# Where the feed-forward weights are cast: all 24 pieces beside the first eight query blocks of a dense attention

**Profiler page.** How to read it: one execution, slowest core, us unless ns; L and a number is a source line. 1 busy time by engine, 2 the same in 40 slices (tenths; PEclk the granted TensorE clock), 3 DMA queues, 4 the chain that set the end, 5 groups by cost and what they waited for, 6 DMA issues and landing times.

```text
span 2592.7 us, 48632 instructions; the slowest of 8 cores (2569.7 to 2592.7 us)
## 1 busy us (share of the span) xinstructions
PE 2444.5 (94%) x16485; PEld 1211.4 (47%) x16696; DVE 1507.4 (58%) x1862; ACT 1388.7 (54%) x1819; POOL 242.5 (9%) x403
## 2 busy tenths in 40 slices
PE   6899999998999999889977999999999999999998
PEld 2444444444554555445533444444444444444443
DVE  6666655556988987778863445344444534444442
ACT  3455558886998977779954333333334233333321
POOL 1000011110000000000000102112010111201120
PEclk9999999999999999989988999999999999999999
DMA  9766365555321313340014325234342433423241
GB/s 205 194 149 138 101 156 108 108 129 135 54 50 30 59 26 66 63 122 26 14 29 178 113 72 155 82 122 128 101 118 78 150 86 122 124 90 113 74 142 61
DMA packets 150935, 263.79 MB, mean 102 GB/s; under 512 B 60464, under 2 KB 101424, under 8 KB 148656
## 3 DMA queue, kind: packets, MB, share of 16 engines
q1 hardware_dynamic: 110272, 140.59, 19.8%
q0 software_dynamic: 40432, 120.09, 19.5%
HBM read 240.18 MB, written 65.54 MB: 118 GB/s over the span
## 4 chain that ended last, share of the span: by engine, by line
PE 76%; issue 8%; DVE 5%; DMA 5%; ACT 5%; SPq 1%; DVEq 0%; POOL 0%; ACTq 0%; POOLq 0%
PE psum L1017 12%; PE psum L993 11%; PE psum L1002 10%; PE psum L621 7%; PE psum L901 4%; PE psum L771 4%; PE psum L646 3%; DVE arena L1542 3%; ACT arena L1193 3%; PE psum L924 2%; PE psum L969 2%; PE psum L736 2%; PE psum L651 2%; PE psum L740 2%; PE psum L744 2%
## 5 line engine op out<-in xcount | busy, mean ns | idle before, releaser
L1193 ACT ACTIVATE arena<-psum 128x1024 bf16<-128x1024 f32 x512 | 520.0, 1023 | 49.2 <-PE psum L745 22.5
L1542 DVE TENSOR_TENSOR arena<-arena 128x1024 f32<-128x1024 f32 x416 | 476.1, 1216 | 64.9 <-ACT arena L1193 64.9
L771 PE MATMUL psum<-arena 64*128 64x512 bf16 x2016 | 400.7, 379 | 0.0
L1295 ACT ACTIVATE arena<-psum 128x512 f32<-128x512 f32 x176 | 105.0, 596 | 461.5 <-PE psum L993 461.3
L993 PE MATMUL psum<-arena 128*128 128x512 bf16 x1382 | 329.0, 379 | 2.8 <-ACT arena L1278 1.5
L1002 PE MATMUL psum<-arena 128*128 128x512 bf16 x1363 | 326.8, 379 | 2.4
L1017 PE MATMUL psum<-arena 128*128 128x512 bf16 x1365 | 312.0, 379 | 1.8
L1634 DVE SCALAR_TENSOR_TENSOR arena<-arena,psum 128x512 f32<-128x512 f32 x176 | 121.0, 687 | 324.5 <-ACT arena L1295 322.8
L621 PE MATMUL psum<-arena 128*128 128x512 bf16 x944 | 217.9, 386 | 5.7 <-DMA arena<-w_in 3.0
L736 PE MATMUL psum<-arena 64*128 64x512 bf16 x512 | 193.8, 379 | 30.8 <-ACT arena L1193 26.8
L1217 ACT ACTIVATE arena<-arena 128x1024 bf16<-128x1024 f32 x96 | 101.0, 1052 | 212.7 <-DVE arena L1618 118.0
(11 more groups left out here) (159 smaller groups left out, 3394.4 us busy)
## 6 DMA issues: line engine op xcount, KB each, us to landing
arena<-wg_bf POOLq DMA_DIRECT2D x176, 256.0 KB, 3.0
arena<-wu_bf POOLq DMA_DIRECT2D x176, 256.0 KB, 3.0
arena<-x SPq DMA_DIRECT2D x64, 512.0 KB, 7.9
out<-arena SPq DMA_DIRECT2D x32, 512.0 KB, 2.9
lat_d<-arena SPq DMA_DIRECT2D x8, 1024.0 KB, 9.3
arena<-wd_bf SPq DMA_DIRECT2D x1, 5632.0 KB, 22.5
wg_bf<-w_gate POOLq DMA_DIRECT2D x7, 768.0 KB, 11.7
wu_bf<-w_up POOLq DMA_DIRECT2D x7, 768.0 KB, 11.1
```

Source lines behind the costliest of these rows:

```text
L771: ins = e.matmul(out=ps[6 + i], lhsT=vtok[rows, kt, i * 128:(i + 1) * 128], rhs=PT5[G % 3][rows, t, i * 512:(i + 1) * 512], start=(kt == 0 ...
L1193: e.activation(out=PT5[G % 3][:, kt % 2, :], in_=psum[:, SLOT_OF[q, kt] % 3 * 1024:SLOT_OF[q, kt] % 3 * 1024 + 1024], func=AF.Exp, scale=S ...
L1542: e.tensor_tensor(out=own, in0=own, in1=P_, op=ALU.add).then_inc(sem("ad"), 1)
```

**Starting point.**

| what | us |
|---|---|
| median of 3 runs (lowest, highest) | 2593.44 (2592.13, 2598.27) |
| the profiled execution: its own time | 2594.38 |
| its span on core 2, the slowest | 2592.7 |
| TensorE busy (94%) | 2444.5 |
| VectorE busy (58%) | 1507.4 |
| ScalarE busy (54%) | 1388.7 |

**Reference program.**

```python
D_MODEL, BATCH, SEQ = 1024, 8, 4096
B_HEADS, B_NOPE, B_ROPE, B_V = 4, 128, 64, 128
D_FF = -(-8 * D_MODEL // (3 * 256)) * 256          # 2816
...
o_a = dilated_attention(qa.reshape(hs_a), ka.reshape(hs_a), va.reshape(hs_a), positions)
...
q_b = jnp.concatenate([q_nope, q_pe], axis=-1)
k_b = jnp.concatenate([k_nope, k_pe], axis=-1)
o_b = dense_attention(q_b, k_b, v_b, (B_NOPE + B_ROPE) ** -0.5).reshape(B, S, B_WIDTH)
mixed = jnp.concatenate([rms_norm(o_a, gout_a[l]), rms_norm(o_b, gout_b[l])], axis=-1)
x = x + mixed @ w_out[l]
... # cross-attention into the memory tokens with w_mq, w_mkv, w_mo
hf = rms_norm(x, norm_ffn[l])
x = x + (jax.nn.silu(hf @ w_gate[l]) * (hf @ w_up[l])) @ w_down[l]
return rms_norm(x, norm_final)
```

**Modification.** Three pieces are issued in each of the blocks 0 to 7, at steps 0, 5 and 10, and none in blocks 8 to 11. The pieces, their sizes and their queue are the same.

```diff
@@ -543,10 +543,8 @@
         def casts(q):
 
-            if q >= 12:
-                return
-            e.wait_ge(sem("PV5"), 16 * q + 6)
-            for piece in (2 * q, 2 * q + 1):
+            for piece in (3 * q, 3 * q + 1, 3 * q + 2):
+                e.wait_ge(sem("PV5"), 16 * q + 5 * (piece % 3))
                 js = slice(3 * (piece % 8), min(3 * (piece % 8) + 3, 22))
@@ -560,8 +558,6 @@
         e.dma_start(out=wmq, in_=w_mq).then_inc(sem("wm"), 16)
         e.dma_start(out=wmo, in_=w_mo).then_inc(sem("wm"), 16)
 
-        for q in range(8, 12):
-            casts(q)
 
         e.wait_ge(sem("wbf"), 16 * 24)
```

**Effect.** Change in run time: -0.98%.

The changed kernel takes 2574.95 us (median of 5 runs) against 2598.27 us of the kernel before in the same comparison; the ratio is 0.9902 with a 95% interval of 0.9873 to 0.9931, about 1% faster. The profiled execution spans 2573.3 us on core 7, its slowest. Cores are compared by a stretch of their own: from the issue of the w_mq load, just ahead of block 8, to the end of the span.

A forecast was written before the change was run, and what follows sets the result against it. TensorE was taken to bound a block and the slowest core to decide: core 2 falls 27 us from 2592.7 to about 2566 us, cores 0 and 7 lose some 19 and 18, giving 2569 us, range 2561 to 2578.

The forecast's parts named there:

- casts cost a block nothing by themselves: Dense attention: a block, TensorE busy 38.3 of 39 us, is as long with two casts as with none.
- only the collision does: Blocks 9, 10, 11: casts issued half a microsecond before the w_out load make it take 13.73, 14.20 and 10.36 us.
- A loss of 27 us on core 2, 19 on core 0 and 18 on core 7: Blocks 9 to 11: waits for w_out lose 9.4, 11.3 and 6.5 us on core 2; cores 0 and 7 lose less.
- one more cast a block disappears in the first half: First half, without w_out loads: a third cast a block, spread over the steps, should add no time.
- The way it was thought to lose: First half: three casts a block cost 4.4 us in each of eight blocks, 35 us, about 2601 us; chance of slower 0.02.
- a few microseconds may stay in block 10: Block 10: w_out shares the queues with x and the mixed heads, issued ahead of them; a few microseconds may remain.
- The step that missed: End of the span: core 2 falls from 2592.7 to about 2566 us; cores 0 and 7 end near 2569 us.

**Why the prediction was right, and where it missed.**

The cause of the gain: before the change, two casts were issued about half a microsecond ahead of the load of one eighth of w_out in query blocks 9, 10 and 11, that load took 10 to 14 us instead of 4, and ScalarE, which scales it between two exponentials, stood still for it. These are the figures of the slowest core; its waits were 7.54, 8.09 and 4.09 us, and without them the four steps from block 8 to block 12 are 26.7 us shorter there. Two runs show it from both sides. With the casts left where they were and only the scaling moved from key tile 20 to 28, the load still took 9 us, but the blocks fell to 38.8 us, and the stretch from the load of w_mq, just ahead of block 8, to the end took 1581.4 to 1585.9 us, like that of the changed kernel (1581.0 to 1584.6) and unlike that of the kernel before (1596.3 to 1609.1). With the casts left in the second half but issued after the scaling, the load took 3.9 us and the stretch 1582.4 to 1584.8 us on six cores; the other two had a granted clock of 0.81 there.

- That casts cost a block nothing by themselves, and only the collision does: right. With casts running in a block of the second half and nothing waiting for w_out, TensorE was 38.34 of 39 us busy at full clock.
- A loss of 27 us on core 2, 19 on core 0 and 18 on core 7: right. The four steps between scalings of w_out, from block 8 to 12, shrank by 26.7 us on core 2, 19.3 on core 0 and 18.2 on core 7. The stretch to the end shrank by 25.2 us on core 2 (1607.6 to 1582.4), 18.6 on core 0 and 17.3 on core 7. The waits themselves were only 19.7, 14.1 and 13.2 us; taking the loss of core 2 from the lengths of blocks rather than from the idle time was what made the sum fit.
- That one more cast a block disappears in the first half, spread over the steps: right. The block stayed at 38.6 us. The spreading has no part in it: with all three casts issued at once the block was 38.6 us too.
- The way it was thought to lose, three casts a block holding up the first half at 4.4 us a block: this did not happen. From the load of w_mkv, ahead of the first cast, to that of w_mq, behind block 7, the cores took 390.3 us with two casts a block and 388.2 with three, on the mean.
- That a few microseconds may stay in block 10, where x and the mixed heads load behind w_out: none stayed. The steps into and out of block 10 took 38.76 and 38.96 us on core 2, and no wait for w_out is left on any core.
- The step that missed: cores 0 and 7 were to end near 2569 us and core 2 at 2566. This subtracted each core's gain from its span before, as if all ahead of block 8 stayed as it was. Core 0 ended at 2553.2, core 2 at 2548.5 and core 7 at 2573.3 us. Core 2 reached the w_mq load 19.0 us earlier than before (966.06 against 985.08), core 0 17.0 us earlier (968.65 against 985.67), core 7 3.2 us later (988.68 against 985.47). Most of that is older than the first cast: at the load of w_mkv, ahead of the dense attention's casts in either kernel, core 2 was 11.6 us early already and core 0 10.5, and core 7 4.7 us late. The rest arises between the two loads, a stretch that takes 384.5 to 396.1 us over the cores of both kernels. Of the 23 us between cores 2 and 7 in the w_mq load, 22 are there at their first cast (619.26 and 641.33 us). In the first 150 us core 2 had TensorE 121.86 us busy at a granted clock of 1.00, core 7 115.32 at 0.95; why the starts differ was not isolated. So the slowest core is now the one with the slowest start, and the 2574.95 us measured lie 6 us above the 2569 us predicted. That the miss is no larger is in part luck: each core was forecast from its start in one execution, and the other two executions of the changed kernel in the ratio took 2571.26 and 2568.25 us, with cores 6 and 5 as the slowest.

Two sentences of the Trainium skill bear on this. "DMA: Bandwidth & Descriptors", section "Issuing engines are not separate DMA queues", says that transfers run on the same DMA engines and interleave whichever engine issues them; the trace agrees, since a load on SyncE's queue took 13.73 us beside casts on GpSimd's queue and 3.8 us (median of five) without them. Its "Rules for kernel authors" advise to issue a transfer early and wait on its semaphore late; the run with the later scaling agrees, with the slow load hidden.

**What to carry to other kernels.**

A bulk transfer without a deadline belongs where no short transfer with a deadline runs: look in the timeline for what is still in flight when a load that stands in the chain of waits is issued. Here the two casts ahead of the first slow load landed 15.3 us after their issue (median of the two). There are two independent cures, to move the bulk or to move the consumer, and each alone was worth nearly the whole gain here. Price a wait by the length of its block and of the block behind it, with and without the wait, not by the idle time in brackets, and when cores start unevenly, compare them from a common event on.

**What the runs showed of the hardware that was not expected.**

A wait cost more than itself. The windows of core 2, kernel before, around its first wait for w_out:

```profile
1041.00:1049.00 8.00, 8.00 (x77) 4.45 (x73) 8.00 (x8) 6.91 (x7) 1.02 (x2) 1.00 0.59 97
1049.00:1057.00 8.00, 1.03 (x10) 0.36 (x6) 2.86 (x3) 1.01 (x1) 0.00 (x0) 0.86 0.99 184
1057.00:1061.00 4.00, 2.81 (x14) 1.28 (x16) 2.78 (x3) 2.99 (x4) 0.00 (x0) 0.50 0.17 35
1061.00:1065.00 4.00, 4.00 (x36) 2.09 (x34) 3.04 (x3) 3.16 (x4) 0.00 (x0) 0.93 0.00 0
1065.00:1069.00 4.00, 4.00 (x40) 2.19 (x36) 4.00 (x5) 3.78 (x4) 0.00 (x0) 1.00 0.00 0
```

TensorE was busy for 1.03 of 8 us, and then, with work again, it was granted half its clock (0.50, that is 1.2 of 2.4 GHz): 14 matmuls in 2.81 busy us, where it does 40 in 4 us at full clock. That fits the two levels which the Trainium skill gives in "TensorE: Matmul & The Clock Gate", Part 1. Three such waits, 19.7 us together, made the four steps 26.7 us longer, and nearly all of the excess lies in the steps behind the waits. With the next wait taken off, these steps were 1.8, 3.0 and 2.1 us longer than the same steps after, and the granted clock in the two stretches of 4 us behind each wait was 0.50 and 0.93, 0.50 and 0.53, 0.50 and 0.73.

Waits of one length do not all cost alike. With two casts alone put back into block 9 of the changed kernel, core 4 waited 2.03 us, kept its clock and took 38.77 us for the next step; core 0 waited 1.98 us, was granted 0.77 and 0.80 in the two stretches behind, and took 40.45 us. The first stretch behind the wait, core 4 and then core 0:

```profile
1034.00:1038.00 4.00, 2.24 (x22) 1.34 (x22) 3.16 (x3) 3.89 (x5) 0.46 (x1) 1.00 0.55 112
...
1038.00:1042.00 4.00, 2.58 (x16) 1.36 (x18) 3.21 (x4) 3.20 (x4) 0.82 (x2) 0.77 0.44 92
```

The delay of the load differs from core to core: in block 9, beside the same two casts, it took 13.7 us on core 2 and 8.9 us on core 4, and the waits were 7.54 and 2.75 us. From issue to landing the DMA engines of core 2 were 0.84 busy (1042 to 1056 us) and those of core 4 1.00 busy (1033.5 to 1042.5 us), but they moved 147 GB/s on core 2 and 209 on core 4. That another core's traffic takes the rest is possible; no run isolates it.
